# Attention of the samples in four column strips of TensorE

## What was changed

Each head gets a strip of 32 columns of TensorE, that is 32 output partitions. For the scores the stationary operand of a head is 32 wide (16 of it in use) and the four heads write to four strips of one tile of 128 rows instead of being summed in 64. For the values the softmax weights become the stationary operand (32 columns: 8 for each of four samples, 24 of them zero) and V moves (128 columns); four samples are accumulated in one strip in PSUM. The weights are kept for four samples (`PTz`), cleared once by GpSimd. The output then has tokens on partitions and is copied out, turned by two transposes and copied into place. Tables of bias and the rows that VectorE and ScalarE handle grow from 64 to 128 partitions.

```diff
--- before.py
+++ after.py
@@ -177,9 +177,9 @@
         cols = sb("cols_sb", [P, NCOL])
         rows = sb("rows_sb", [P, 512])
         bias_p = sb("bias_p", [P, H, 512])
-        bias_s = sb("bias_s", [64, PAST + NEW])
-        bias_own = sb("bias_own", [64, NSEQ, SAMP])
-        work_s = sb("work_s", [64, 2 * (PAST + SAMP)])
+        bias_s = sb("bias_s", [P, PAST + NEW])
+        bias_own = sb("bias_own", [P, NSEQ, SAMP])
+        work_s = sb("work_s", [P, 2 * (PAST + SAMP)])
         S_sb = sb("S_sb", [P, 256])
         small = sb("small", [P, 736])
 
@@ -272,7 +272,7 @@
                 for h in range(H):
                     sp.dma_start(bias_p[:, h, :], bass.AP(rd.tensor, h * RP + 127, [[H * RP - 1, P], [1, 512]])).then_inc(rel_in, 16)
                     for c in range(2):
-                        r = h * 16 + c * 8
+                        r = h * 32 + c * 8
                         sp.dma_start(bias_s[r:r + 8, :], bass.AP(rd.tensor, h * RP + 255, [[H * RP - 1, 8], [1, PAST + NEW]])).then_inc(rel_in, 16)
                 sp.wait_ge(rel_in, 12 * 16)
                 sp.wait_ge(x_in, 32)
@@ -283,6 +283,7 @@
                 st.did(dve.memset(x_sb[64:P, 4, :], 0.0))
                 st.did(dve.memset(r4[:, :, REL:RP], 0.0))
                 st.did(dve.memset(bias_own[:, :, :], NEG))
+                st.did(dve.memset(bias_s[:, :], 0.0))
                 st.settle()
                 dve.wait_ge(consts_in, 64)
                 dve.tensor_copy(relb_bc, bc(relb, 2, P)).then_inc(rel_copied, 1)
@@ -538,7 +539,7 @@
             root = room[:, 2128:2208]
             rinv = room[:, 2208:2288].rearrange("p (i n) -> p i n", i=TILES)
             lprod = room[:, 2304:2432].rearrange("p (a n) -> p a n", a=2)
-            coef = lam[0:64, 4:5]
+            coef = lam[:, 4:5]
             with stage(nc, "sq_ready", "ssq_steps", "mean_ready", "root_ready", "lam_sum", "lam_exp", "qk_ready", "t_done", "q_out",
                        "k_out", "rows_out") as (block, sq_ready, ssq_steps, mean_ready, root_ready, lam_sum, lam_exp, qk_ready,
                                                 t_done, q_out, k_out, rows_out):
@@ -580,7 +581,7 @@
                     st.link(dve.tensor_tensor(lam[:, 2:3], lam[:, 0:1], lam[:, 1:2], ALU.subtract))
                     st.link(dve.tensor_tensor(lam[:, 2:3], lam[:, 2:3], col("lam_init"), ALU.add))
                     st.link(dve.tensor_scalar(lam[:, 3:4], lam[:, 2:3], -1.0, None, ALU.mult))
-                    st.link(dve.scalar_tensor_tensor(coef, C("is_c1")[0:64], lam[0:64, 3:4], C("is_c0")[0:64], ALU.mult, ALU.add))
+                    st.link(dve.scalar_tensor_tensor(coef, C("is_c1"), lam[:, 3:4], C("is_c0"), ALU.mult, ALU.add))
                     for i in range(TILES):
                         dve.wait_ge(t_done, 2 * i + 2)
                         dve.tensor_copy(KT[:, :, i * P:(i + 1) * P], ps[:, (2 * i + 1) % 8, :].rearrange("p (h t) -> p h t", h=H)).then_inc(k_out, 1)
@@ -708,20 +709,21 @@
                     finish(len(au) - 1)
 
 
-            QX = room[:, 0:2048].rearrange("p (b h r) -> p b h r", b=NSEQ, h=H)
+            QX = room[:, 0:1024].rearrange("p (b h r) -> p b h r", b=NSEQ, h=H)
             NPG = 4
             pages = [a[:, 0:2048].rearrange("p (m j n) -> p m j n", m=2, j=PAGES)
                      for a in (room[:, 2048:4096], room[:, 4096:6144], slot(0, 2), arena[:, 34 * SLOT:ARENA])]
             KTb = room[:, 6144:8192].rearrange("p (s h t) -> p s h t", s=2, h=H)
             W_ = PAST + SAMP
             Ss = work_s[:, 0:2 * W_].rearrange("p (s k) -> p s k", s=2)
-            PTa = room[:, 8192:8384].rearrange("p (j r) -> p j r", j=3)
-            PTs = room[:, 8384:8384 + 192].rearrange("p (s j h q) -> p s j h q", s=2, j=3, h=H)
-            ms = stat[0:64, 32:48].rearrange("p (s n) -> p s n", s=2)
+            PTa = room[:, 8192:8576].rearrange("p (j r) -> p j r", j=3)
+            oc_rows = room[:, 8576:8832]
+            PTz = hC[:, 0].rearrange("p (s j h r) -> p s j h r", s=4, j=3, h=H)
+            ms = stat[:, 32:48].rearrange("p (s n) -> p s n", s=2)
             with stage(nc, *(f"{m}_in{n}" for m in "kv" for n in range(NPG)), "qx_steps", "kt_done", "kt_a", "kt_v", "s_done", "biased", "max_ready", "exp_done",
-                       "p_steps", "p_ready", "pt_done", "pta_steps", "pt_ready", "pv_done", "oc_ready", "pid_in") as (
+                       "p_steps", "p_ready", "pt_done", "pta_steps", "pt_ready", "pv_done", "oc_ready", "pid_in", "ptz_clear", "oc_rows_out", "oc_turned") as (
                     block, k_in0, k_in1, k_in2, k_in3, v_in0, v_in1, v_in2, v_in3, qx_steps, kt_done, kt_a, kt_v, s_done, biased, max_ready, exp_done,
-                    p_steps, p_ready, pt_done, pta_steps, pt_ready, pv_done, oc_ready, pid_in):
+                    p_steps, p_ready, pt_done, pta_steps, pt_ready, pv_done, oc_ready, pid_in, ptz_clear, oc_rows_out, oc_turned):
                 k_in, v_in = (k_in0, k_in1, k_in2, k_in3), (v_in0, v_in1, v_in2, v_in3)
 
                 @block.sync
@@ -762,9 +764,9 @@
                         if b >= 2:
                             pe.wait_ge(biased, 2 * (b - 1))
                         for h in range(H):
-                            pe.matmul(ps[0:64, 2 + b % 2, 0:PAST], QX[:, b, h, :], KTb[:, b % 2, h, :], start=(h == 0), stop=(h == 3))
+                            pe.matmul(ps[32 * h:32 * h + 32, 2 + b % 2, 0:PAST], QX[:, b, h, :], KTb[:, b % 2, h, :], start=True, stop=True, skip_group_check=True)
                         for h in range(H):
-                            last = pe.matmul(ps[0:64, 2 + b % 2, PAST:W_], QX[:, b, h, :], KT[:, h, SEQ:TOK], start=(h == 0), stop=(h == 3))
+                            last = pe.matmul(ps[32 * h:32 * h + 32, 2 + b % 2, PAST:W_], QX[:, b, h, :], KT[:, h, SEQ:TOK], start=True, stop=True, skip_group_check=True)
                         last.then_inc(s_done, 1)
 
                     def turn(b):
@@ -773,17 +775,20 @@
                             pe.wait_ge(pt_ready, b - 1)
                         for j in range(3):
                             k = min(P, W_ - j * P)
-                            last = pe.transpose(ps[0:k, 4 + b % 2, j * 64:j * 64 + 64], Ss[:, b % 2, j * P:j * P + k], C("ident")[0:64, 0:64])
+                            last = pe.transpose(ps[0:k, 4 + b % 2, j * P:(j + 1) * P], Ss[:, b % 2, j * P:j * P + k], C("ident"))
                         last.then_inc(pt_done, 1)
 
                     def values(b):
                         pe.wait_ge(v_in[b % NPG], 32 * (b // NPG + 1))
                         pe.wait_ge(pt_ready, b + 1)
-                        for h in range(H):
-                            o = ps[:, 6, h * 64 + b * NEW:h * 64 + (b + 1) * NEW]
-                            for j in range(PAGES):
-                                pe.matmul(o, pages[b % NPG][:, 1, j, h * P:(h + 1) * P], PTs[:, b % 2, j, h, :], start=(j == 0), stop=False)
-                            last = pe.matmul(o, hC[0:64, 4, 1024 + h * P:1024 + (h + 1) * P], PTs[0:64, b % 2, 2, h, :], start=False, stop=True)
+                        if b == 0:
+                            pe.wait_ge(ptz_clear, 1)
+                        for j in range(PAGES + 1):
+                            for h in range(H):
+                                o = ps[32 * h:32 * h + 32, 6, (b // 4) * P:(b // 4 + 1) * P]
+                                w, v = ((PTz[:, b % 4, j, h, :], pages[b % NPG][:, 1, j, h * P:(h + 1) * P]) if j < PAGES else
+                                        (PTz[0:64, b % 4, 2, h, :], hC[0:64, 4, 1024 + h * P:1024 + (h + 1) * P]))
+                                last = pe.matmul(o, w, v, start=(b % 4 == 0 and j == 0), stop=(b % 4 == 3 and j == PAGES), skip_group_check=True)
                         last.then_inc(pv_done, 1)
                     for b in range(NSEQ + 3):
                         if b < NSEQ:
@@ -794,6 +799,14 @@
                             turn(b - 2)
                         if b >= 3:
                             values(b - 3)
+                    pe.wait_ge(oc_rows_out, 1)
+                    for g in range(2):
+                        last = pe.transpose(ps[:, 7, g * P:(g + 1) * P], oc_rows[:, g * P:(g + 1) * P], C("ident"))
+                    last.then_inc(oc_turned, 1)
+
+                @block.gpsimd
+                def _(pool):
+                    pool.memset(PTz, 0.0).then_inc(ptz_clear, 1)
 
                 @block.scalar
                 def _(act):
@@ -808,7 +821,10 @@
                             act.wait_ge(max_ready, u + 1)
                             act.activation(Ss[:, u % 2, :], Ss[:, u % 2, :], ACT.Exp, bias=ms[:, u % 2, 0:1], accum_out=ms[:, u % 2, 1:2]).then_inc(exp_done, 1)
                     act.wait_ge(pv_done, NSEQ)
-                    act.copy(OC[:, :, SEQ:TOK], ps[:, 6, 0:256].rearrange("p (h t) -> p h t", h=H)).then_inc(oc_ready, 1)
+                    act.copy(oc_rows, ps[:, 6, 0:2 * P]).then_inc(oc_rows_out, 1)
```

(20 more changed lines are left out.)

## The program it belongs to

```python
qi: (sample, 8 queries, 4 heads, 2, 64)   k: (sample, 256 + 8 keys, 4 heads, 2, 64)   v: (sample, 256 + 8, 4 heads, 128)
s = jnp.einsum('bqhcd,bkhcd->bchqk', qi, k).astype(jnp.float32) * scale + bias
s = jnp.where(rel <= 0, s, -jnp.inf)
p = jax.nn.softmax(s, axis=-1)
pd = p[:, 0] - lam * p[:, 1]
return jnp.einsum('bhqk,bkhe->bqhe', pd.astype(v.dtype), v)
```

## Where the time went without the edit

| what | value |
|---|---|
| time, median of 3 | 5086.79 us |
| the profiled execution: time, span | 5093.05 us, 5091.2 us |
| granted TensorE clock, mean | 0.898 |
| busy share TensorE / weight load / VectorE / ScalarE / GpSimd | 82 / 70 / 62 / 29 / 27 % |
| touched stage, first layer: first VectorE work, last value product | 352.15 us, about 447 us |
| TensorE busy from 390 to 440 us, granted clock there | 50.0 of 50 us, 0.67 |
| TensorE busy from 440 to 450 us, granted clock there | 7.8 of 10 us, 0.50 |

### Its profile

How to read it: one execution, slowest core, us unless ns; L and a number is a source line. 1 busy time by engine, 2 the same in 40 slices (tenths; PEclk the granted TensorE clock), 3 DMA queues, 4 the chain that set the end, 5 groups by cost and what they waited for, 6 DMA issues and landing times. The chain is left out here.

```text
span 5091.2 us, 79448 instructions
## 1 busy us (share of the span) xinstructions
PE 4157.7 (82%) x30616; PEld 3540.1 (70%) x30616; DVE 3136.0 (62%) x5966; ACT 1473.9 (29%) x2720; POOL 1363.4 (27%) x862
## 2 busy tenths in 40 slices
PE   6956494855899999999979654858568999999998
PEld 5945484755789867777779444847457888777776
DVE  2065535597798887744421646346967978887444
ACT  2131211238432222222222312113493322222221
POOL 2300011200003577623322001112000045875232
PEclk9976787889999999999989657879799999999999
DMA  3211001203558999979721100012035599999797
GB/s 107 64 50 38 2 11 43 71 24 138 174 154 291 352 363 354 349 259 315 277 76 59 64 15 2 13 41 78 34 149 170 151 315 351 360 375 322 269 313 253
DMA packets 460938, 871.26 MB, mean 171 GB/s; under 512 B 223072, under 2 KB 279200, under 8 KB 456704
## 3 DMA queue, kind: packets, MB, share of 16 engines
q1 hardware_dynamic: 350080, 465.13, 28.0%
q0 software_dynamic: 110592, 402.70, 21.2%
HBM read 805.56 MB, written 61.58 MB: 170 GB/s over the span
## 5 line engine op out<-in xcount | busy, mean ns | idle before, releaser
L2104 PE MATMUL ps<-w_split,c_split 128*128 128x512 f32 x4608 | 1108.9, 394 | 0.0
L153 PE MATMUL ps<-x_split,w_split 128*128 128x384 f32 (+1 forms) x3104 | 1026.4, 331 | 91.7 <-PEq L129 53.9
L2104 PEld LDWEIGHTS ps<-w_split,c_split 128*128 128x128 f32 x4608 | 853.7, 188 | 277.3 <-issue 108.9
L155 PE MATMUL ps<-x_split,w_split 128*128 128x384 f32 (+1 forms) x3104 | 1005.5, 324 | 0.0
L154 PE MATMUL ps<-x_split,w_split 128*128 128x384 f32 (+1 forms) x3104 | 1004.7, 324 | 0.0
L153 PEld LDWEIGHTS ps<-x_split,w_split 128*128 128x128 f32 x3104 | 589.9, 190 | 218.2 <-issue 119.6
L154 PEld LDWEIGHTS ps<-x_split,w_split 128*128 128x128 f32 x3104 | 590.6, 190 | 4.1
L155 PEld LDWEIGHTS ps<-x_split,w_split 128*128 128x128 f32 x3104 | 589.2, 190 | 0.0
L2033 ACT CAST w_split<-arena 128x1024 fp32r<-128x1024 f32 x256 | 268.7, 1050 | 1074.0 <-PE ps L2104 1073.4
L2197 DVE CUSTOM_DVE_ANT_0 arena<-arena 128x1024 f32<-128x1024 f32 x384 | 467.0, 1218 | 106.7 <-DMA arena<-pk_u_rows,rows_sb 81.2
L2066 POOL DMA_INDIRECT arena<-pk_u_rows,arena x128 | 174.7, 1365 | 1179.1 <-DVEq L2262 1025.7
(11 more groups left out here) (394 smaller groups left out, 6140.8 us busy)
## 6 DMA issues: line engine op xcount, KB each, us to landing
arena<-pk_u SPq DMA_DIRECT2D x256, 512.0 KB, 7.2
arena<-pk_v SPq DMA_DIRECT2D x256, 512.0 KB, 6.3
g_scratch<-arena SPq DMA_DIRECT2D x24, 2048.0 KB, 6.3
arena<-g_scratch SPq DMA_DIRECT2D x128, 384.0 KB, 8.4
arena<-w_in SPq DMA_DIRECT2D x28, 1024.0 KB, 5.3
arena<-pk_wq SPq DMA_DIRECT2D x16, 1024.0 KB, 6.4
arena<-cache_k SPq DMA_DIRECT2D x32, 256.0 KB, 2.7
arena<-cache_v SPq DMA_DIRECT2D x32, 256.0 KB, 3.6
```

The lines of the kernel that those rows point to most:

```text
L153: pe.matmul(out, lhi, rhi, start=(n == 0), stop=False)
L155: last = pe.matmul(out, llo, rhi, start=False, stop=(n == len(terms) - 1))
L2104: done = pe.matmul(ps[:, 1 + 2 * j + n, :], c_of[hc], vs[:, s, hv, n * 512:(n + 1) * 512], start=first and m == 0, stop=last and m == 2, s ...
```

## A guess before measuring

The prediction took TensorE to set the stage's pace at 10.17 us a sample, then SyncE at about 6.5 us; 29 us off each layer, 58 in all, gave 5029 us, 8 times in 10 between 5006 and 5062.

## Timing with the edit

Faster: a run takes 1.2% less time than it did.

With the change the kernel took 5022.89 us (median of four runs, 5020.07 to 5025.05) against 5086.2 us, now the median of four executions of the kernel before: 63.3 us less, a ratio of 0.9878 with a 95% interval of 0.9863 to 0.9893.

A forecast was written before the change was run, and what follows sets the result against it.

The forecast's parts named there:

- What the change removed: In one stage of each layer TensorE sets the pace, 10.17 us a sample, 5.2 us of it value products.
- The clock: Value products seem to hold the stage's granted clock at 0.67; afterwards a sample costs 5.1 us at full clock, 6.5 mixed.
- The overlap of the strips: Four 32-column strips of TensorE work together; per sample at full clock scores take 1.5 us and values 1.7 us.
- What takes over: SyncE reading page numbers then paces the stage, about 6.5 us a sample; it ends near 417 and not 448.
- VectorE's work: In the stage it grows by about 0.3 us a sample and stays hidden.
- The sum: The change takes 29 us off each layer, 58 in all.
- The other side: Strips do not overlap and clock stays at half: 13.1 us a sample, ending at 5134 us; slower given 0.04.

## Review

### Why the prediction was right

**What the change removed.** The prediction said that TensorE sets the pace before the change, at 10.17 us a sample, and that the 5.2 us of value products, which load a 128-column weight to move 8 columns, are the cost. Replacing them is the main cause of the 63.3 us: with the new value products alone and the scores as they were, the kernel took 5030.92 us, and the two touched stages fell from 197.0 to 136.8 us, 60.2 of the 64.6 us that the whole change takes off them. With the scores in strips and the old value products the kernel took 5074.29 us, and the stages lost 8.5 us. The Trainium skill, TensorEngine Tiling (Array Packing), section Performance Considerations, advises this swap of the stationary and the moving operand together with column tiling where the moving side is at most 32 wide; these traces agree, at 5.2 us a sample before and 1.3 us after. One part of the step was too wide: TensorE sets the pace only from the fifth sample on. The keys of the first four start within 0.4 us of each other in both kernels (376.64 us for the fourth before, 376.30 us after).

**The clock.** The prediction took the 8-column products to hold the clock down and gave no price for what that cost. In the kernel before, the granted clock was 0.70 from 370 to 440 us. With the scores shortened and these products kept it was 0.52 there; with these products replaced and the scores kept it was 1.00 from 366 to 412 us. The price shows in the kernel before with its page numbers read early: one round ran at a granted 1.00 and took 7.11 us, with 3.43 us of value products, and later ones at 0.66 took 10.35 us. So some 3 us of the old 10.17 us a sample are an effect of the clock (an estimate from these rounds), and of the 5.2 us of value products about 3.4 us would remain at full clock. The prediction put all 5.2 us down to the load of 128 columns. In the changed kernel the clock is still only 0.63 from 360 to 400 us, where TensorE is busy 25.4 of 40 us; with the new value products and the long scores it was 0.94 there, busy 27.9 us. Which difference between the two decides is not shown. It costs little, since in all but one of the seven rounds between the first keys and the last TensorE had to wait for keys anyway.

**The overlap of the strips.** The mechanism was right and the size of its term was off. The prediction put the value products at 1.7 us a sample and the scores at 1.5 us at full clock, without a working; they took 1.00 us and, from 403.30 to 404.04, 0.74 us. It had measured other 32-column products of the kernel, 179 ns a record of 512 columns, and this price, scaled to 128 columns, gives 1.07 us for the 24 records of the values. Put into one strip, the same 24 records took 2.92 us, so side by side they run 2.9 times as fast. Against the 3.43 us of the old products at full clock, letting V move saves 0.5 us and the overlap a further 1.9 us a sample. The Trainium skill, TensorEngine Tiling (Array Packing), section Overview (Theoretical Speedup), names up to 4 for 32 columns; the 2.9 measured is below that. With keys 1.09, scores 0.74, turn 0.55 and values 1.00 us a sample needs 3.4 us at full clock where 5.1 us was estimated. The time hardly shows this error, since TensorE sets the pace after the change in one round only.

**What takes over.** The prediction let SyncE's reading of page numbers set the pace, near 6.5 us a sample, with the last keys issued near 399.5, arriving near 403 and the stage done near 417. They were issued at 398.84 and turned from 402.28, the samples' keys came 6.2 us apart on average (358.65 to 402.28), and the last copy ended at 416.0. That it is the reading, and not the transfers or VectorE, is shown by the changed kernel with its page numbers read one stage earlier: 4975.85 us, 3.97 us a sample. The same edit in the kernel before left its round at 10.35 us. VectorE's work grew by about 0.3 us a sample, as predicted (21.8 to 24.0 us for eight), but did not stay wholly hidden: TensorE waited 4.3 us in the first layer's stage for weights from VectorE, and not at all before.

**The sum.** 29 us a layer were predicted, the stages lost 31.6 and 33.0 us. Forecast 5029 us, measured 5022.89 us. Worked through, the prediction's own 448 less 417 gives 31 us; it rounded this down.

**The other side.** The prediction's case for a slower kernel was strips that do not overlap and a clock that stays at half, 13.1 us a sample. Half clock came, for a good part of the stage. With all four heads' values in one strip, so without overlap there, the kernel still took only 5041.31 us: the granted clock was 1.00 from 384.41 to 420 us, and the values needed 2.92 us there and not the 5.1 us of that case. The scores kept their overlap in this kernel; without it in both no run was made.

**What the change did not bring.** It took 93.9 us of work off TensorE for 63.3 us of time. Much of the rest went into waiting: in the first layer's stage TensorE waits 22.4 us for keys where it waited 14.4 us, and 4.3 us for weights from VectorE where it did not wait. Shortening the scores added only 4.4 us of stage to what the value products brought (136.8 to 132.4), since it shortens work on an engine that is mostly no longer what the stage waits for. Reading the page numbers early takes a further 39.5 us off the stages.

### What to carry to other kernels

Where a product loads 128 columns to move 8, try the narrow side as the stationary one, in strips, and let the wide one move. Here 24 records of the old form took 3.43 us at full clock, 24 of the new form 2.92 us in one strip and 1.00 us in four. Look at the granted clock too: with the old form in the stage it was 0.70 and 0.52, and at a lower clock everything beside these products took longer as well. Before such a change look at the engine that issues the transfers: its interval between two samples (6.66 us here) is the floor that you land on, and registers can be read a stage early (39.5 us here). Halves of a change are not to be priced by busy time: shorter scores were worth 8.5 us of stage with one bottleneck and 4.4 us with another, of some 40 us of TensorE time (31.0 to 11.0 us in each layer).

### What the runs showed of the hardware that was not expected

- Less work on TensorE came with a lower clock for the work beside it: with the scores in strips and the old value products the granted clock from 370 to 440 us fell from 0.70 to 0.52, and the untouched value products of a sample went from 4.4 to 5.74 us.
- One round of the old kernel's work took 7.11 us at a granted 1.00 and 10.35 us at 0.66, with TensorE busy all the time in both.
- 24 records of 128 columns in four strips took 1.00 us at full clock and 1.66 us at half, a ratio of 1.66 and not 2; in one strip they took 2.92 us at full clock.
- Reading two page numbers into SyncE's registers cost about 4.3 us between two key issues (6.42 us apart with it, 2.08 us without).
